# Re-timing four VectorE steps and one TensorE step in the mix phase of a two-layer transformer block

### What does this kernel compute?

```python
def gated_deltanet_branch(qkv, z, b, a, conv_w, a_log, dt_bias, norm_g):
    ...
    qkv = jax.nn.silu(causal_depthwise_conv(front(qkv.astype(f32)), conv_w.astype(f32)))
    ...
    q = l2_normalize(q.reshape(B, Lp, GDN_HEADS, GDN_DK))
    k = l2_normalize(k.reshape(B, Lp, GDN_HEADS, GDN_DK))
    ...
    o = chunked_gated_delta_rule(bhl(q), bhl(k), bhl(v), bhl(g), bhl(beta))   # a triangular solve per chunk
    o = rms_norm(o, norm_g) * jax.nn.silu(z.astype(f32).reshape(B, L, GDN_HEADS, GDN_DV))
    ...
def fox_branch(qkv, f_logit, q_norm_g, k_norm_g, f_bias):
    ...
        s = jnp.einsum('bhqd,bhkd->bhqk', qs, k).astype(jnp.float32) * scale
        s = s + cq[..., :, None] - c[..., None, :]                            # the fox bias
        s = jnp.where(kpos[None, :] <= qpos[:, None], s, -jnp.inf)
        p = jax.nn.softmax(s, axis=-1).astype(v.dtype)
    ...
def hybrid_layer(...):
    p = u @ w_in                                                              # streamed weights
    ...
```

### Which lines change?

Five entries of two tables move; the instructions stay the same. TensorE's `turn` (the transposes of key and value) goes from block 84 to 85. On VectorE, `fox bias` goes from 72 to 107, `silu z` from 76 to 121 (block 9 of the next window), `qk` from 92, ahead of `level 0`, to 96, behind it, and `y lo` from 184 (block 72 of the next window) to 222 (block 110 of it), with the last head's at its old place.

```diff
         PE_PLAN = (
-            (28, "columns"), (80, "k sum"), (84, "turn"), (87, "qk"), (88, "kk"), (96, "fq sum"), (97, "transpose"),
+            (28, "columns"), (80, "k sum"), (85, "turn"), (87, "qk"), (88, "kk"), (96, "fq sum"), (97, "transpose"),
             (101, "prod", 1), (104, "fk sum"), (107, "step", 1), (110, "turn inverse", 1), (110, "prod", 2), (112, "step", 2),
...
         DVE_PLAN = (
             (36, "conv", "v"), (49, "conv", "q"), (51, "silu", "v"), (60, "conv", "k"), (62, "silu", "q"),
-            (68, "silu", "k"), (71, "unit k"), (72, "g diff"), (72, "fox bias"), (76, "silu", "z"), (84, "decay b"),
-            (86, "b mat"), (92, "qk"), (96, "level", 0), (98, "mask", 1), (99, "q dec"), (103, "unit fq"),
-            (105, "unit fk"), (108, "level", 1), (112, "inverse turned", 1), (112, "mask", 2), (112, "level", 2), (114, "inverse turned", 2), (114, "mask", 3),
-            (114, "logits"), (119, "level", 3), (120, "soft"), (120, "inverse turned", 3), (120, "mask", 4), (127, "level", 4), (127, "meta", 0),
+            (68, "silu", "k"), (71, "unit k"), (72, "g diff"), (84, "decay b"),
+            (86, "b mat"), (96, "level", 0), (96, "qk"), (98, "mask", 1), (99, "q dec"), (103, "unit fq"),
+            (105, "unit fk"), (107, "fox bias"), (108, "level", 1), (112, "inverse turned", 1), (112, "mask", 2), (112, "level", 2), (114, "inverse turned", 2), (114, "mask", 3),
+            (114, "logits"), (119, "level", 3), (120, "soft"), (120, "inverse turned", 3), (120, "mask", 4), (121, "silu", "z"), (127, "level", 4), (127, "meta", 0),
...
-            (182, "y"), (184, "y lo"))
+            (182, "y"), (184, "last y lo"), (222, "y lo"))
...
-                         "state": dve_state, "y": dve_y, "y lo": dve_y_lo}
+                         "state": dve_state, "y": dve_y, "y lo": lambda n: n < HEADS and dve_y_lo(n),
+                         "last y lo": lambda n: n == HEADS and dve_y_lo(n)}
```

### Where does the old version spend its time?

One profiled execution on the slowest core, in us unless ns is written; L12 is line 12 of the kernel. 1 busy time (PEld: TensorE's weight loads), 2 busy tenths in 40 slices (PEclk: granted clock), 3 DMA queues, 4 the chain that ended last, 5 costly groups with the idle time before them and its releaser, 6 DMA issues.

```text
span 2763.9 us, 50784 instructions
## 1 busy us (share of the span) xinstructions
PE 2731.6 (99%) x17645; PEld 2460.9 (89%) x17645; DVE 2016.8 (73%) x3665; ACT 1408.5 (51%) x2437; POOL 289.8 (10%) x259
## 2 busy tenths in 40 slices
PE   7999999999999999999999999999999999999998
PEld 7999999999999888888888888888888998888887
DVE  7887888788788666567765665756777777788876
ACT  6556655655565443444443443534545555445553
POOL 0000000000000000004700000000370001500014
PEclk9999999999999999999999999999999999999999
DMA  6444444444444555556555555555555444544445
GB/s 218 151 154 139 155 140 158 138 148 152 146 149 137 183 182 190 189 184 220 176 197 188 184 192 183 193 194 182 196 179 175 165 168 160 184 166 143 145 156 182
DMA packets 130235, 472.74 MB, mean 171 GB/s; under 512 B 15136, under 2 KB 15136, under 8 KB 129952
## 3 DMA queue, kind: packets, MB, share of 16 engines
q1 hardware_dynamic: 126144, 457.37, 49.1%
q0 software_dynamic: 3936, 13.34, 1.6%
HBM read 468.40 MB, written 2.25 MB: 170 GB/s over the span
## 4 chain that ended last, share of the span: by engine, by line
PE 95%; DVE 2%; ACT 1%; issue 1%; DMA 0%; DVEq 0%; ACTq 0%; SPq 0%
PE bank L317 41%; PE bank L318 21%; PE bank L319 7%; PE bank L321 7%; PE bank L320 7%; PE bank L818 1%; PE bank L864 1%; PE bank L873 1%; DVE w_lo L293 1%; PE bank L1088 1%; PE bank L1248 0%; PE bank L930 0%; PE bank L1165 0%; ACT w_hi L287 0%; PE bank L1264 0%
## 5 line engine op out<-in xcount | busy, mean ns | idle before, releaser
L293 DVE TENSOR_TENSOR w_lo<-raw,w_hi 128x1024 fp32r<-128x1024 f32 x862 | 1058.1, 1252 | 136.6 <-ACT w_hi L287 132.5
L287 ACT ACTIVATE w_hi<-raw 128x1024 fp32r<-128x1024 f32 x862 | 896.1, 1052 | 433.6 <-PE bank L318 421.6
L317 PE MATMUL bank<-ya,w_hi 128*128 128x512 f32 x1792 | 625.3, 393 | 0.7 <-DVE h L2209 0.7
L317 PE MATMUL bank<-ux,w_hi 128*128 128x512 f32 x1744 | 621.1, 398 | 0.1
L318 PE MATMUL bank<-ya,w_lo 128*128 128x256 f32 x1792 | 500.9, 279 | 0.0
L318 PE MATMUL bank<-ux,w_lo 128*128 128x256 f32 x1744 | 487.6, 280 | 0.0
L319 PE MATMUL bank<-u,w_hi 128*128 128x272 f32 (+1 forms) x1296 | 409.8, 316 | 5.6 <-DVE u L444 3.7
L317 PEld LDWEIGHTS bank<-ya,w_hi 128*128 128x128 f32 x1792 | 336.6, 188 | 77.3 <-issue 2.2
L317 PEld LDWEIGHTS bank<-ux,w_hi 128*128 128x128 f32 x1744 | 327.6, 188 | 74.1 <-issue 2.9
L321 PE MATMUL bank<-u,w_lo 128*128 128x272 f32 (+1 forms) x1296 | 372.7, 288 | 0.0
L320 PE MATMUL bank<-u,w_hi 128*128 128x272 f32 (+1 forms) x1296 | 372.3, 287 | 0.0
(11 more groups left out here) (411 smaller groups left out, 3799.6 us busy)
## 6 DMA issues: line engine op xcount, KB each, us to landing
raw<-in_stream SPq DMA_DIRECT2D x864, 512.0 KB, 3.4
mix_row<-rows POOLq DMA_DIRECT2D x16, 408.0 KB, 4.5
xT<-in_xT SPq DMA_DIRECT2D x4, 544.0 KB, 5.5
mix_coef_m<-meta_rows POOLq DMA_DIRECT2D x16, 128.0 KB, 4.2
h<-in_xT POOLq DMA_DIRECT2D x1, 2048.0 KB, 9.5
out_dram<-h SPq DMA_DIRECT2D x8, 256.0 KB, 2.4
consts<-in_consts POOLq DMA_DIRECT2D x1, 1817.0 KB, 9.5
meta_rows<-mix_b_mat POOLq DMA_DIRECT2D x16, 1.0 KB, 2.9
```

The costliest lines, as they stand in the source:

```text
L287: act.activation(w_hi[:, slot], raw[:, slot], ACT.Copy).then_inc(hi_ready, 1)
L293: dve.tensor_tensor(w_lo[:, slot], raw[:, slot], w_hi[:, slot].bitcast(F32), ALU.subtract).then_inc(lo_ready, 1)
L317: pe.matmul(o, a, x, start=first, stop=False)
```

### How fast was the old version?

| what | value |
|---|---|
| median time | 2766.52 us |
| profiled execution: its time, its span | 2765.66 us, 2763.9 us |
| TensorE matmul busy, whole span | 2731.6 us (99%) |
| VectorE busy, ScalarE busy | 2016.8 us (73%), 1408.5 us (51%) |
| chain that ended last | TensorE 95%, VectorE 2%, ScalarE 1% |
| 164 to 216 us, one stretch of the mix phase: TensorE, VectorE, ScalarE busy | 51.80, 43.36, 29.99 of 52.00 us |
| 500 to 1000 us, mean of one: `f_bias` (L1880), `z_silu` (L1845), `ya` low half (L2037), `qk` (L1932) | 428, 416, 418, 417 ns |
| one head: TensorE's sum of the squares of fq (L818, "fq sum") starts at | 497.20 us |

### What was predicted before the run?

TensorE was taken as all but saturated in the mix phase, so only bubbles before its weight loads could move. Product 2 0.47 us late in 16 heads gave 7.5 us more; forecast 2773.5 us, range 2764 to 2778.

### What happened to the run time?

Run time stayed within half a per cent, up by 0.42%.

The changed kernel takes 2777.61 us median (2777.42 to 2778.2, 6 runs) against 2766.48 us (2764.97 to 2766.84, 6 runs): 1.0042 times the time before, 95% interval 1.0032 to 1.0052. It is 11.1 us slower: the forecast's direction, and just inside the top of its range (2778), but over half as much again as the 7.0 us between the forecast of 2773.5 us and the kernel before.

A forecast was written before the change was run, and what follows sets the result against it.

The forecast's parts named there:

- the 1.5 us of work taken from it ahead of block 96: VectorE before block 96: cannot run ahead, as its split needs ScalarE's rounded slab; gains 0.1 us at most.
- TensorE's turn: TensorE's wait for the scaled key, 0.29 us a head: saved, but mostly comes back at the fq sum.
- the bubble at product 1: TensorE's wait of 0.31 us for level 0: goes, as VectorE hands over level 0 some 0.4 us sooner.
- the 0.23 us by which level 1 had been ready too early: Slack before product 2: masked level 1 ready at 504.27 us, wanted at 504.50 us; the fox bias takes about 0.7 us.
- product 2 would start 0.47 us late in each head: TensorE at product 2: fox bias before level 1 delays its start to near 504.97 us, even after the saved bubble.
- The step that failed: Sum over the kernel: 16 heads times 0.47 us at product 2, 7.5 us more.
- z's gate and the low half fall into waits of VectorE: VectorE, moved z's gate and low half behind the fox bias: both fall into its waits.
- The strongest way to the other side: VectorE reaches level 1 early enough to hide the fox bias: 2757 us; chance of any faster result 0.15.
- both bubbles: TensorE's waits per head, 0.31 us for level 0 and 0.29 us for the scaled key; rival: 16 times 0.6 us saved.

### Why was the prediction right in its direction and wrong in its size?

The main cause was named: the 11.1 us come from the fox bias, which the change puts on VectorE right in front of level 1 of the inverse. Moved alone onto the kernel before, it costs 10 us (2776.3 against 2766.25 us); put back alone in the changed kernel, it leaves nothing of the loss (2766.6 us). Level 1 came later, and TensorE, which had saved 0.36 us a head up to there, waited 0.65 us for it.

In what follows, a head is counted from TensorE's sum of the squares of the key (the k sum); a bubble is a wait in front of a TensorE weight load that repeats in every head; product 1 and product 2 are TensorE's products that read level 0 and level 1 of VectorE, step 2 is the TensorE step behind product 2, and the fk sum (the sum of the squares of fk) comes between product 1 and step 1.

- That VectorE cannot use the 1.5 us of work taken from it ahead of block 96 to run ahead of that block was right. With the three steps (the fox bias, z's gate, the low half) away it stands 1.07 us for a slab that ScalarE has not rounded yet, and its split at block 96 starts 0.03 us after ScalarE ends the slab, as it started 0.1 us after it before. Work taken out ahead of such a wait buys nothing behind it; work put in behind it delays what follows by its whole length: with the fox bias moved alone, level 1 started 0.69 us later.
- That it is the place and not the lateness which costs was shown by moving the fox bias five blocks later, behind level 2, where VectorE waits for a slab anyway: 2766.8 us, no loss.
- That TensorE's turn (the transposes of key and value) at block 85 gains nothing was right. The product of q and k starts 0.25 us sooner in each head, and the sum of the squares of fq at the same time as before, because the square that it needs starts 7.98 us after the k sum either way: ScalarE works up to it almost without a gap. With the turn moved alone the kernel took 2766.4 us.
- That the bubble at product 1 goes when the decayed qk stands behind level 0 was right: 0.28 us a head, and 0.08 us more by the fk sum, against the 0.3 us expected. But the decayed qk is not its only remedy: the fox bias moved away alone already brought product 1 0.20 us sooner, since level 0 stands ahead of the split at block 96. With only the decayed qk and the turn moved the kernel took 2764.3 against 2766.38 us, by the interval at most 0.15% less and perhaps nothing: a TensorE that comes sooner to product 2 meets a level 1 that comes no sooner, and the 0.23 us by which level 1 had been ready too early turn into a wait.
- That product 2 would start 0.47 us late in each head was near: 0.45 us in the trace. In part that is luck. The masked level 1 came 0.05 us sooner than the prediction had it, and TensorE started 0.05 us after it where the prediction allowed 0.02 us.

The step that failed is the sum: it took the 0.47 us at product 2 for the whole price of a head, 7.5 us in 16 heads (and the forecast of 2773.5 us lies 0.5 us under even that). The head ends 0.73 us later. Two terms stood at nothing.

First, the cost behind a wait. A product whose weight load had to wait costs more than the wait: 0.11 us between product 2 and step 2. The matmul of the next block starts 0.25 us after a product 2 that waited (511.01, 511.26 us), and 0.14 us after one that did not (504.50, 504.64 us, kernel before):

```profile
511.01 0.49 PE L864 MATMUL bank<-mix_part,mix_b_mat 128*128 128x128 f32 x2
511.26 0.37 PE L319 MATMUL bank<-u,w_hi 128*128 128x272 f32 x1
```

```profile
504.64 0.37 PE L319 MATMUL bank<-u,w_hi 128*128 128x272 f32 x1
```

The Trainium skill's page "TensorE: Matmul & The Clock Gate" says, under "Step-by-step: what each phase is for", that TensorE can pull weight loads ahead of matmuls still in flight. The trace agrees: product 1 of the changed kernel, which waits for nothing, has its load at 505.67 us, 0.13 us ahead of its multiplication at 505.80 us; at product 2 the load and the multiplication both start at 511.01 us, so the load is not hidden.

```profile
505.67 0.32 PEld L864 LDWEIGHTS bank<-mix_part,mix_b_mat 128*128 128x128 f32 x2
```

Second, z's gate. The prediction had z's gate and the low half fall into waits of VectorE, which held for the low half only. z's gate stands straight in front of level 4, with no idle time around it:

```profile
519.15 1.22 DVE L293 TENSOR_TENSOR w_lo<-raw,w_hi 128x1024 fp32r<-128x1024 f32 x1
520.28 0.42 DVE L1845 SCALAR_TENSOR_TENSOR mix_z_silu<-mix_th,mix_z_raw 128x256 f32<-128x256 f32 x1
520.62 0.28 DVE L1959 TENSOR_TENSOR mix_inv<-mix_inv,bank 128x128 f32<-128x128 f32 x1
520.93 0.29 DVE L1962 TENSOR_TENSOR mix_part<-mix_inv,consts 128x128 f32<-128x128 f32 x1
521.28 0.30 PEld L864 LDWEIGHTS bank<-mix_part,mix_b_mat 128*128 128x128 f32 x2
```

Product 5, which reads level 4, needs the part that ends at 520.93 + 0.29 = 521.22 us, and starts at 521.28 us; up to the fox output, the next TensorE step, 0.15 us a head are lost, 0.10 us of it behind the product that had waited. With z's gate and the low half put back the kernel took 2774.8 us, 2.8 us less. So a head is 0.45 us at product 2, 0.11 us behind the product that waited, 0.15 us for z's gate: 0.71 us, and 16 of them are 11.4 us.

With the fox bias alone put back, what is left of the change cancels out: 0.14 us a head is saved by step 2, and the same is lost again up to the fox output, with z's gate still in front of level 4. That is why putting back this one step undoes the whole 11.1 us (2766.6 us), where alone it costs 10 us.

The strongest way to the other side was that VectorE comes to level 1 early enough to hide the fox bias and both bubbles go for good, 0.6 us a head and 2757 us. No run is on its side: even with the fox bias, z's gate and the low half all left at their old places, TensorE keeps only 0.11 us a head.

### What carries over to other kernels?

A step taken out of a busy engine buys time only up to that engine's next wait on another; look for that wait before the gain is carried forward, and put a moved step into one (the fox bias was free at either side of the stretch from block 96 to level 1, and cost 10 us inside it). A bubble in front of the busiest engine is a gain only if what that engine meets next can come sooner too: here the square of fq and level 1 could not. And for every step put in, take the slack of the first consumer behind it, also for the small ones: z's gate of 0.42 us cost 0.15 us a head, the low half of 0.42 us nothing that the trace shows.

### What did the runs show of the hardware?

A product on TensorE that waits for its operand costs some 0.1 us beyond the wait: 0.10 to 0.12 us behind product 2 in the one head read of each kernel in which it waited, 0.10 us behind product 5 of the changed kernel, 0.08 us between product 1 and the fk sum in the kernel before, where product 1 waited. The matmul rows, whose ends are modelled, show it as a longer duration (0.49 or 0.46 us instead of 0.38 us). A VectorE result reached TensorE some 0.05 us after its end: `mix_part` ended at 510.67 + 0.29 = 510.96 us, and the load that needed it started at 511.01 us.
